# Two expert stages of a two-block layer: small products gathered into two runs a period, and eight load slots for seven

### Which function is being tuned?

```python
def hier_moe(h, wr_g, br_g, wr_e, br_e, w_gate, w_up, w_down):
    t = h.reshape(-1, D)                                   # 256 x 1024
    ...
    combine = jnp.sum(jax.nn.one_hot(expert_id, N_EXPERTS_2, dtype=f32) * top_w[..., None], axis=1)
    hid = jax.nn.silu(jnp.einsum('td,edf->etf', t, w_gate)) * jnp.einsum('td,edf->etf', t, w_up)
    hid = hid * combine.T[:, :, None].astype(hid.dtype)
    out = jnp.einsum('etf,efd->td', hid, w_down)
    return out.reshape(B, S, D)

def second_block(x, ...):
    h = h + hybrid_mixer(rms_norm_2(h, norm1_g[l]), ...)
    h = h + hier_moe(rms_norm_2(h, norm2_g[l]), ...)
    return rms_norm_2(h, final_norm_g)
```

### What was edited?

In the list of steps of a period, the transpose of the hidden values and the four scatter products of pair p - 2 now stand together after the second gate product, and the two gathers and the transpose of the next pair's selection together after the second up product. The steps of the other engines move with them. The experts get an eighth slot (index 7). In the first stage it lies beyond the mixers' memory, which is trimmed for that, and takes the second load without a wait; in the second stage it takes the eighth load, after the same wait as the slot before it. A scratch area of the DMA program is set to 1024 bytes a partition.

```diff
--- before.py
+++ after.py
@@ -21,7 +21,7 @@
 NEG = -1e30
 SLOT = 4096
 NSLOT = 3
-NMORE = 4
+NMORE = 5
 CAP = 64
 PAIRS = 8
 H64 = (slice(0, 64), slice(64, 128))
@@ -172,8 +172,9 @@
 def first_slots(tag, at):
 
 
+
     r = [(at + k) % NSLOT for k in range(NSLOT)]
-    return [r[0], 3, 4, 5, r[1], r[2], 6] if tag == "_1" else [r[0], 3, 4, r[1], r[2], 5, 6]
+    return [r[0], 7, 3, 4, 5, r[1], r[2], 6] if tag == "_1" else [r[0], 3, 4, r[1], r[2], 5, 6, 7]
 
 
 def load_plan():
@@ -211,30 +212,28 @@
         if p % 2 == 0:
             add("select", g)
         product("gate", p, 0)
+        for j in range(2):
+            add("result", p - 2, j)
+        product("gate", p, 1)
         add("turn_hidden", p - 1)
-        add("result", p - 2, 0)
-        product("gate", p, 1)
+        for j in range(2):
+            for i in range(NT):
+                add("scatter", p - 2, j, i)
         add("turned_hidden", p - 1)
-        add("result", p - 2, 1)
-        add("scatter", p - 2, 0, 0)
+        for j in range(2):
+            for i in range(NT):
+                add("scattered", p - 2, j, i)
         product("up", p, 0)
-        add("gather", g, q)
-        add("scattered", p - 2, 0, 0)
-        add("scatter", p - 2, 0, 1)
         product("up", p, 1)
-        add("gathered", g, q)
-        add("scattered", p - 2, 0, 1)
         add("hidden", p)
-        add("scatter", p - 2, 1, 0)
+        for k in range(2):
+            add("gather", g, q + k)
+        add("turn_select", p + 1)
+        for k in range(2):
+            add("gathered", g, q + k)
+        add("turned_select", p + 1)
         product("down", p - 1, 0)
-        add("gather", g, q + 1)
-        add("scattered", p - 2, 1, 0)
-        add("scatter", p - 2, 1, 1)
         product("down", p - 1, 1)
-        add("gathered", g, q + 1)
-        add("scattered", p - 2, 1, 1)
-        add("turn_select", p + 1)
-        add("turned_select", p + 1)
     for j in range(2):
         add("result", PAIRS - 1, j)
     for i in range(NT):
@@ -325,7 +324,7 @@
 
 
         stack1 = ExitStack()
-        size = 31000 + plen
+        size = 32820
         arena = Arena(stack1.enter_context(nc.sbuf_tensor("mixers_1", [P, size], F32)), size)
         params = arena.get(plen)
 
@@ -350,7 +349,7 @@
         q_da = arena.get(NT, 512)
         o_da = q_da
         bonus, gate_rw = arena.get(2, S), arena.get(2, S)
-        nstat = arena.get(4 * NT + 64)
+        nstat = arena.get(4 * NT + 48)
         lam_s = arena.get(8)
         neg_lam = lam_s[:, 5:6]
         half_b, mid, carry = arena.get(4), arena.get(4), arena.get(2)
@@ -2805,7 +2804,8 @@
 
                 for k, name in enumerate(expert_loads(tag)):
                     if k < NSLOT + NMORE and load.place[name] >= NSLOT:
-                        e.wait_ge(*(early if k <= NSLOT else released[mixed]))
+                        if not (tag == "_1" and load.place[name] == 7):
+                            e.wait_ge(*(early if k <= NSLOT + (tag == "_1") else released[mixed]))
                     else:
                         e.wait_ge(*free_of(load.before(name)))
                     fetch(name, expert_slot(name))
@@ -2991,7 +2991,7 @@
     from concourse.bass_utils import run_bass_kernel_spmd as _run
 
     arrays = arrange(inputs)
-    nc = _bacc.Bacc("TRN2", target_bir_lowering=False, num_devices=1)
+    nc = _bacc.Bacc("TRN2", target_bir_lowering=False, num_devices=1, dynamic_dma_scratch_size=1024)
     program(nc, arrays)
     r = _run(nc, [{"in_" + n: a for n, a in arrays.items()}], core_ids=[0])
     return r.results[0]["out_0"]
```

### What does the profiler show before the change?

The page is one execution under the profiler, slowest core; times in us unless marked ns, Lnnn a source line. Parts: engine busy times, 40 slices in busy tenths (PEclk is TensorE's granted clock), DMA queues, the critical chain, the costliest instruction groups (busy, mean ns, idle before and its releaser), DMA issues.

```text
span 1006.1 us, 12310 instructions
## 1 busy us (share of the span) xinstructions
PE 949.8 (94%) x5044; PEld 550.6 (55%) x5044; DVE 449.8 (45%) x973; ACT 242.2 (24%) x472; POOL 40.8 (4%) x39
## 2 busy tenths in 40 slices
PE   6999989989999999979997999999998999999995
PEld 6845667554333333339996866666766333333332
DVE  4545577362223222247495767835266122222224
ACT  2421335020000000025455355432242010000002
POOL 1013220000000000000000000000000000000000
PEclk9999999989999999999999999999997999999998
DMA  9442220668999999984652233344487899999993
GB/s 366 167 167 84 84 84 1 251 267 345 431 427 426 428 427 427 425 346 142 259 206 107 84 126 126 126 161 170 171 353 301 367 427 427 427 427 429 427 429 145
DMA packets 21071, 276.45 MB, mean 275 GB/s; under 512 B 2448, under 2 KB 2704, under 8 KB 3856
## 3 DMA queue, kind: packets, MB, share of 16 engines
q1 hardware_dynamic: 20720, 273.54, 66.7%
q10 hardware_dynamic: 288, 2.02, 0.5%
HBM read 274.51 MB, written 1.05 MB: 274 GB/s over the span
## 4 chain that ended last, share of the span: by engine, by line
PE 82%; DMA 7%; DVE 7%; ACT 2%; issue 1%; POOL 0%; POOLq 0%; SPq 0%; DVEq 0%; ACTq 0%
PE bank L1145 20%; PE bank L1161 10%; PE bank L628 6%; PE bank L1336 6%; PE bank L668 4%; PE bank L669 4%; PE bank L670 4%; PE bank L643 3%; DMA weight_ring<-in_w_dn 3%; DMA more_slots<-in_w_dn 3%; PE bank L1116 2%; PE bank L1002 2%; PE bank L1181 2%; PE bank L703 2%; PE bank L705 2%; PE bank L704 2%
## 5 line engine op out<-in xcount | busy, mean ns | idle before, releaser
L1145 PE MATMUL bank<-more_slots,experts 128*64 128x512 f32 x592 | 134.3, 597 | 0.7 <-DMA more_slots<-in_w_gu 0.7
L1898 DVE TENSOR_TENSOR weight_rest<-weight_ring,w_hi 128x1024 fp32r<-128x1024 f32 (+1 forms) x72 | 83.9, 1193 | 64.7 <-ACT w_hi L1729 64.4
L1145 PE MATMUL bank<-weight_ring,experts 128*64 128x512 f32 x432 | 98.6, 598 | 0.5 <-DVE experts L1898 0.5
L1729 ACT ACTIVATE w_hi<-weight_ring 128x1024 fp32r<-128x1024 f32 (+1 forms) x72 | 71.7, 1033 | 51.5 <-DMA weight_ring<-in_w_in 21.3
L1683 ACT ACTIVATE yg_hi<-bank 128x512 fp32r<-128x512 f32 x32 | 18.8, 595 | 265.6 <-PE bank L1161 265.6
L1898 DVE TENSOR_TENSOR resid<-resid,bank 128x512 f32<-128x512 f32 x72 | 48.5, 682 | 76.2 <-PE bank L1182 67.4
L1898 DVE TENSOR_TENSOR experts<-bank,consts 128x512 f32<-128x512 f32 x40 | 27.3, 690 | 121.8 <-PE bank L1118 118.8
L1145 PEld LDWEIGHTS bank<-more_slots,experts 128*64 128x64 f32 x592 | 40.1, 137 | 74.0 <-issue 72.3
L668 PE MATMUL bank<-w_hi,x_lo 128*128 128x512 f32 (+1 forms) x176 | 70.7, 401 | 2.4 <-ACT mixers L1820 1.7
L669 PE MATMUL bank<-w_hi,x_hi 128*128 128x512 f32 (+1 forms) x176 | 68.6, 390 | 0.0
L670 PE MATMUL bank<-weight_rest,x_hi 128*128 128x512 f32 (+1 forms) x176 | 67.9, 386 | 0.0
(11 more groups left out here) (311 smaller groups left out, 1380.0 us busy)
## 6 DMA issues: line engine op xcount, KB each, us to landing
more_slots<-in_w_gu SPq DMA_DIRECT2D x37, 2048.0 KB, 18.2
weight_ring<-in_w_gu SPq DMA_DIRECT2D x27, 2048.0 KB, 16.8
more_slots<-in_w_dn SPq DMA_DIRECT2D x17, 2048.0 KB, 19.7
weight_ring<-in_w_dn SPq DMA_DIRECT2D x15, 2048.0 KB, 22.3
weight_ring<-in_w_mg SPq DMA_DIRECT2D x8, 2048.0 KB, 8.1
weight_ring<-in_w_in SPq DMA_DIRECT2D x6, 2048.0 KB, 9.1
weight_ring<-in_w_in_a SPq DMA_DIRECT2D x5, 2048.0 KB, 7.6
weight_ring<-in_w_out SPq DMA_DIRECT2D x4, 2048.0 KB, 7.7
```

Of the source, the lines that this page charges most:

```text
L1145: t = e.matmul(f.ap[H64[y], :], xg[:, 4 * h + d, 64 * y:64 * y + 64], w[:, y, d, :], start=h == 0 and d == 0, stop=h == 1 and d == 3)
L1729: e.activation(hi, src, ACT.Copy).then_inc(split_hi.sem, split_hi.give((name, c)))
L1898: return e.tensor_tensor(o, a, b, op)
```

### What were the times without the change?

| | us |
|---|---|
| median of 3 runs | 1008.35 (1007.18 to 1010.15) |
| profiled execution, its own time | 1008.03 |
| its span | 1006.1 |
| PE busy | 949.8 (94%) |
| VectorE (DVE) busy | 449.8 (45%) |
| ScalarE (ACT) busy | 242.2 (24%) |

### What was expected?

TensorE and the weight loads were taken to run level in both expert stages. Gains of 4.9 (stage one), 3.5 (stage two) and 0.6 us (both tails) sum to 9.0 us, giving 999.4 us, range 997.0 to 1003.0.

### What happened to the run time?

Faster: a run takes 0.9% less time than it did.

The changed kernel took 1001.65 us, the median of 5 runs (997.62 to 1002.61), beside 1008.35 us before (1006.35 to 1010.56): a ratio of 0.991, 95% interval 0.9891 to 0.9929. Run once more, it took 1000.79 us beside 1009.63 us, ratio 0.9899 (0.9876 to 0.9922). All executions of the study together have medians of 1009.86 us before (35) and 1000.93 us after (11), 8.9 us apart. The profiled execution had a time of 1001.85 us and a span of 1000.0 us.

A forecast was written before the change was run, and what follows sets the result against it.

The forecast's parts named there:

- 4.9 for stage one: Stage one: the eighth slot's extra load goes out in idle time, so every later load moves up 4.9 us.
- 3.5 us: Start of stage two: the extra load fills the gap in the loads from 782.0 to 785.5 us, gaining 3.5 us.
- Neither half pays much alone: Both expert stages: TensorE and weight loads run level, so neither regrouping nor eighth slot would pay much alone; no size given.
- What a small block costs: PE's periods: 0.2 us per small block, six blocks become two, 0.8 us a period; only makes room once PE waits.
- The tail: End of each stage: all four scatters ahead of the last two down products take some 0.3 us more off.
- The strongest doubt: PE waits twice a period, 0.7 us each, for VectorE's copies; time about 1013 us; given little chance, slower 0.02.

### Why was the prediction right?

The predicted 999.4 us (range 997.0 to 1003.0) stands against 1001.65 us measured, faster by 6.7 us in the first comparison and 8.8 us in the second; over all executions the medians lie 8.9 us apart, with 9.0 forecast.

**The main cause: the loads of both expert stages start earlier, and the loads set each stage's end.** In the kernel before, the DMA engines moved 426 to 427 GB/s without a hole through each stage and stood still only around its first product, with seven slots full and the first product not done. With the eighth slot and the new order, the product that waits for the last load but two came 198.65 us after the stage's first product before and 194.07 us after it now: 4.6 us in stage one; in stage two it was 198.78 and is 195.07 us: 3.7 us. The forecast had 4.9 for stage one, a whole load. In the four other traces with eight slots there and the new order, that product came 193.7 to 194.0 us after the first, so the gain is 4.6 to 5.0 us.

For stage two the forecast had 3.5 us, the length of a window with a DMA share of 0.27. That row says that 73% of the window was missing, 2.6 us; the term was the window's length and not what its share gives. The hole was wider than the window: from 781 to 787 us the kernel before moved 311, 49, 0, 0, 229 and 328 GB/s, 3.9 us short of 427 GB/s, and 3.7 us were gained. That 3.5 came close is in part luck. The size hangs on when the first product frees its slot. With the slot taken out of stage two alone, the new order kept, the first product came 1.1 to 1.3 us sooner behind the issue of the loads; the hole was 2.3 to 2.5 us, and from that issue to the product that waits for the last load but two it took 2.4 us longer than in the changed kernel, in two traces.

The Trainium skill (DMA: Bandwidth & Descriptors, Where 436 GB/s comes from) puts the ceiling of a core's DMA ports at 435 GB/s; the 424 to 427 GB/s of these traces over 190 us agree, and only windows of a few us read above it (440 GB/s from 782.0 to 785.5 us). No run moved the loads faster over a stage; what was gained came from moving them earlier.

**Neither half pays much alone.** The prediction said so from PE and DMA both being full. With the new order alone the kernel took 0.9988 of the time before (0.9970 to 1.0006): PE was busy 182.98 of 190.50 us in place of 189.55, and the difference turned into waits for loads. With the slot alone PE was busy 190.50 of 190.50 us, and the stages shrank by 1.7 and 1.8 us, against 5.1 and 4.2 with both. The two halves give 0.5 + 0.6 and 1.7 + 1.8 us apart, 4.6 us, and 9.3 us together: each lifts the limit that the other runs into. As whole kernels the sum is less clear, since the kernel with the slot and the old order took 0.9926 of the time (0.9898 to 0.9954), a gain of 6.4 us where its stages gave 3.5. By the times alone that kernel has most of the gain; that neither half pays much alone rests on the traces, and where the other 3 us come from is open. It also has the trimmed mixer memory and the DMA scratch setting of the change, which no run parts from the slot.

**What a small block costs was sized too low, off the path.** The forecast was 0.2 us for each block taken away, 0.8 us a period. Measured: a period of 27.25 us became 25.9 us, 1.3 us less. The small products give 0.7 us, close to the forecast. The other 0.6 us, which it did not have, is in the large ones: a product between two others takes 3.43 us, where one with a small block beside it takes 3.5 to 3.6 us. In the kernel with the new order alone this room could be seen as waits for loads (8.4 us in stage one), and it brought nothing. The large products run on 128 x 64 tiles and the small ones mostly on 128 x 128. The Trainium skill (TensorEngine Tiling (Array Packing), Key Properties) says that a change of the tiling mode drains the engine; the 0.2 us that each block cost agree with that, though the operand types change there too, and no run parts the two.

**The tail.** 0.3 us a stage were forecast for having all four scatters ahead of the last two down products. With the new order alone, which moves no load, each stage ended 0.5 to 0.6 us sooner.

**The strongest doubt did not come true.** Four scatters in a row need a bank that VectorE must free, and PE was feared to wait for that. In the period of the changed kernel that was read, the four scatters take 0.23 us a matmul with no gap and the gathers wait for nothing, and over stage one the waits of PE for other engines than DMA sum to 2.8 us, as before; VectorE was busy 46 of 190 us in both.

**What the forecast left out.** The profiled spans differ by 6.1 us, not by 9. The first product of stage one came 0.9 us later (0.7 us in the second trace), and the steps between the two expert stages, which nobody changed, took 2.3 us more, in both traces of the changed kernel. Nearly all of the 2.3 us is the gap behind stage one, in which PE stood 1.2 us longer, and the matmuls behind it, which had half clock up to 456 us and lost 2.3 us by it, less 1.0 us at the scatters, which had half clock in the kernel before. A kernel with the same steps had full clock from 451 us on. Whether any of this belongs to the change is not settled. The medians of all executions, 8.9 us apart, hold more of the 9.3 us of the stages than the two profiled executions do: the profiled one lay 1.8 us below the median before, and 0.9 us above it after.

### What carries over to other kernels?

Where PE and the DMA engines are both full in a stage, find which one ends it: look for the wait in front of its last products, and for the hole at its beginning. A deeper prefetch is worth what the DMA engines stand idle before the first buffer comes free, at most one load for each slot, and only if the compute engine has room to follow. How long they stand idle depends on how soon the first product comes behind the loads, so measure such a gain from where the loads are issued too, and not only from the first product. Shortening the compute engine's work makes that room and is worth next to nothing by itself. Small matmuls of another shape are best kept together, and what that saves is to be read from the whole period, the neighbours' durations too.

### What did the runs show of the hardware that was not expected?

- Large products back to back take 3.43 us each, beside 3.58 us with small products of another shape on both sides, so a small block costs its neighbour as well.
- Behind the branch at the end of the first expert stage PE issued nothing for 4.7 us, even matmuls whose operands had been there all along. In the changed kernel its next matmuls started 1.9 us after their input was written, though the profile puts the whole gap of 5.0 us down to VectorE.
- The same steps between the two stages took from 334.9 to 338.7 us in seven traces, with 17 to 27 us of them at half clock. A difference of 2 us between two single traces of 1000 us says nothing of a change; the lengths of the stages, taken twice for two of the kernels, repeated within 0.4 us.
